# A decoder step on one core: the new tokens' blocks are chosen in the stage of the prompt's keys, and their loads are issued by two queues at constant addresses

### What does this kernel compute?

```python
q, kc, vc, ks, vs, kw, vw, gates, cb, u = mixer_inputs(h_s, *lw)
o_c, p_c = cmp_branch(q, join_pad(past_kc, kc), join_pad(past_vc, vc), pos_s, ...)   # 256 compressed keys
idx = select_blocks(p_c, pos_s)        # 8 blocks of 64 tokens: first, last two, and the 5 best by p_c
o_s = sel_branch(q, join_pad(past_ks, ks), join_pad(past_vs, vs), pos_s, idx, rel_bias)
o_w = win_attend(q, pos_s, kw_all, vw_all, k_pos, rel_bias)                           # last 512 tokens
o_att = gates[..., 0] * o_c + gates[..., 1] * o_s + gates[..., 2] * o_w

def select_blocks(p, q_pos):           # importance of a block: p summed over 4 heads and 2 compressed keys
    imp = p.reshape(B, G, R, Tq, ns, ratio).sum(axis=(2, 5))
    score = jnp.where(forced, FORCE, jnp.where(j <= cur, imp, NEG))
    _, idx = lax.top_k(score, min(TOP_N, ns))
```

### What does the change do?

The new tokens' compressed scores, softmax, ranking and block numbers move from `sample` to `prompt_keys`, among the work on the prompt's values; the loads of their small inputs move there too, to ScalarE's queue. Scores are computed directly as 64 rows: the weights are the queries, padded with zeros to 64 columns per token, the keys move, and the eight tokens accumulate in one bank. The block numbers become row numbers for 128 partitions by a small product and stay in SBUF. In `sample` both queues read seven of them per token and issue seven loads, written out for the eight tokens without a loop; ScalarE's queue loads the window keys ahead of the first token and the window values behind it, and its engine computes the window's exponential after the second token. TensorE waits for each token's loads by itself. The cached blocks and the values of both groups lie in 128 partitions, and all three branches accumulate in one bank.

```diff
+ROWS = NB * NH
+PACKED = 128 + ROWS + 128 + NB
...
 def prompt_keys(nc, d, t):
 
     with ExitStack() as ctx:
...
         sem = ctx.enter_context(semaphores(nc, "pk_"))
         vT = t["S"]
...
+        g_, tri = t["S"][0:24, 2, 0], t["S"][:, 2, 1, 0:128]
...
+        DV = ["s_cmp", "nm_cmp", "rec_cmp", "p_cmp", "pair_sum", "pages_f", "even", "odd", "gated_cmp", "imp", "top", "index", "float",
+              "plus_one", "c_v_new", "pick0", "pick1", "pick2", "pick3", "pick4", "ph1", "ph2", "phys_own", "c_pT_cmp", "rows"]
...
+        PE = ["R_cmp", "imp", "v_new", "pT_cmp", "rows"]
...
+            @block.gpsimd
+            def _(pool):
+                own = Own(pool)
...
+                own(pool.memset(qz[:], 0.0), s_z, 1)
+                pool.wait_ge(s_q, 16)
+                for g in range(2):
+                    r = slice(64 * g, 64 * g + 64)
+                    for b in range(NB):
+                        a = NH * b + 4 * g
+                        pool.tensor_copy(qz[r, b, a:a + 4], qn[r, :, b]).then_inc(s_qz, 1)
+                pool.wait_ge(s_nr, 16)
+                pool.tensor_copy(bias_c[:, 252:256], t["near"][:, 31:128:32]).then_inc(s_bc, 1)
...
+
             @block.tensor
             def _(pe):
+                pe.wait_ge(s_qz, 2 * NB)
+                for b in range(NB):
+                    mm = pe.matmul(psC[:], qz[:, b], t["kcT"][:, NCP + 256 * b:NCP + 256 * b + 256], start=(b == 0), stop=(b == NB - 1))
+                mm.then_inc(s_mm, 1)
...
+                    if q == 1:
+                        pe.wait_ge(s_dv, dv_at["pair_sum"])
+                        pe.matmul(psI[:], own4, junk[:], start=True, stop=True).then_inc(s_mm, 1)
...
+                pe.wait_ge(s_vn, 32)
+                for k in range(2):
+                    mm = pe.transpose(psN[:, k], vn[:, k], t["ident"][:])
+                mm.then_inc(s_mm, 1)
...
+                pe.wait_ge(s_dv, dv_at["phys_own"])
+                pe.matmul(psJ[:, 0:7 * NB], lead, ph8[:].rearrange("p b s -> p (b s)"), start=True, stop=True).then_inc(s_mm, 1)
 
             @block.scalar
             def _(act):
+                ld = lambda a, b, s=s_c: act.dma_start(a, b).then_inc(s, 16)
+                ld(qn[:], d["qT"][:, :, col].rearrange("r p n -> p r n"), s_q)
+                ld(t["near"][:], line(512, [1, 129]), s_nr)
+                ld(pack[:], d["rank_consts"])
+                with nc.allow_non_contiguous_dma(reason="a few values per row"):
+                    ld(pti[:], bass.AP(tensor=d["page_table"].tensor, offset=0, ap=[[NPAGE, NB], [0, NH], [1, NPAGE]]))
+                    for k in range(3):
+                        ld(gr[:, k:k + 1], bass.AP(tensor=d["gT"].tensor, offset=NH * k * NTOK + SEQ, ap=[[1, NB], [NTOK, NH], [1, 1]]))
+                    ld(half_row[:], d["half_row"])
+                for k, v in enumerate(("vs", "vw")):
+                    ld(vn[:, k], d["kvT"][KVROW[v], :, col], s_vn)
+                ld(t["bias_win"][:], line(129, [1, 512]), s_l)
+                ld(t["ksn"][:], d["kvT"][KVROW["ks"], :, col], s_l)
+                ld(t["kwn"][:], d["kvT"][KVROW["kw"], :, col], s_l)
+                act.wait_ge(s_dv, dv_at["nm_cmp"])
+                act.activation(p[:], p[:], ACT.Exp, bias=mx[:], accum_out=rsm[:]).then_inc(s_ac, 1)
...
+                dve.wait_ge(s_c, 16 * 6)
+                dve.wait_ge(s_bc, 1)
+                dve.wait_ge(s_mm, pe_at["R_cmp"])
+                step("s_cmp", dve.scalar_tensor_tensor(p[:], psC[:], SC, bias_c[:], ALU.mult, ALU.add))
+                step("nm_cmp", dve.tensor_reduce(mx[:], p[:], X, ALU.max, negate=True))
+                dve.wait_ge(s_ac, 1)
+                step("rec_cmp", dve.reciprocal(rsm[:], rsm[:]))
+                step("p_cmp", dve.tensor_scalar(p[:], p[:], rsm[:], None, ALU.mult))
+                pv = p[:].rearrange("p (j w) -> p j w", w=2)
+                step("pair_sum", dve.scalar_tensor_tensor(junk[:], pv[:, :, 0], 1.0, pv[:, :, 1], ALU.mult, ALU.add))
+                copy_v(0)
+                copy_v(1)
+                step("pages_f", dve.tensor_copy(pb2[:, :, 1], pti[:]))
+                step("even", dve.tensor_scalar(pb2[:, :, 0], pb2[:, :, 1], 2.0, None, ALU.mult))
+                step("odd", dve.tensor_scalar(pb2[:, :, 1], pb2[:, :, 0], 1.0, None, ALU.add))
+                step("gated_cmp", dve.tensor_scalar(p[:], p[:], gr[:, 0:1], None, ALU.mult))
+                dve.wait_ge(s_mm, pe_at["imp"])
+                step("imp", dve.tensor_copy(imp[:], psI[:]))
+                step("top", dve.max(top[:], imp[:, 1:127]))
+                step("index", dve.max_index(idx[:], top[:], imp[:, 1:127]))
+                for q in range(2, 8):
+                    copy_v(q)
+                step("float", dve.tensor_copy(idf[:], idx[:]))
+                step("plus_one", dve.tensor_scalar(idf[:], idf[:], 1.0, None, ALU.add))
+                dve.wait_ge(s_mm, pe_at["v_new"])
+                step("c_v_new", dve.tensor_copy(t["v_new"][:], psN))
+                blocks = pb2[:].rearrange("p a b -> p (a b)")
+                for k in range(5):
+                    step(f"pick{k}", dve.scalar_tensor_tensor(junk[:], iota, idf[:, k:k + 1], blocks, ALU.is_equal, ALU.mult,
+                                                              accum_out=ph[:, 2 + k:3 + k]))
+                step("ph1", dve.tensor_copy(ph[:, 0:1], blocks[:, 0:1]))
+                step("ph2", dve.tensor_copy(ph[:, 1:2], blocks[:, 127:128]))
...
+                step("phys_own", dve.tensor_tensor(ph8[:], every, its, ALU.mult))
...
+                dve.wait_ge(s_mm, pe_at["pT_cmp"])
+                step("c_pT_cmp", dve.tensor_copy(t["pT_cmp"][:], psP[:]))
+                dve.wait_ge(s_mm, pe_at["rows"])
+                step("rows", dve.tensor_scalar(t["block_rows"][:], psJ[:, 0:7 * NB], half_row[:], None, ALU.add))
...
+DIRECT = 8
...
-        def load_selected(eng, g):
-            with eng.Fori(0, NB) as b:
-                phys = [eng.value_load(prow[0:1, ds(b * 56 + (28 * g + s), 1)], min_val=0, max_val=d["sel_kv"].shape[0] - 1)
-                        for s in range(7)]
-                for s, v in enumerate(phys):
-                    eng.dma_start(kv[:, ds(b, 1), g, :, s + 1].rearrange("p a k n -> p (a k) n"),
-                                  d["sel_kv"][ds(v, 1), g].rearrange("a p k n -> (a p) k n")).then_inc(s_sel, 16)
...
+        blocks = d["sel_kv"].rearrange("a g p k n -> (a g p) (k n)")
+        row = lambda b, s: t["block_rows"][:, 7 * b + s:7 * b + s + 1]
+
+        def load_direct(eng, g, b):
+            first = [eng.value_load(t["block_rows"][64 * g:64 * g + 1, 7 * b + s:7 * b + s + 1], min_val=0,
+                                    max_val=blocks.shape[0] - 64) for s in range(7)]
+            for s, v in enumerate(first):
+                eng.dma_start(kv[64 * g:64 * g + 64, b, s + 1].rearrange("p k n -> p (k n)"),
+                              blocks[ds(v, 64)]).then_inc(s_direct[b][g], 16)
...
+                for b in range(DIRECT):
+                    load_direct(sp, 0, b)
+                    if b == 0:
+                        sp.wait_ge(s_z, 1)
                         for g in range(2):
...
+                            sp.dma_start(kv[64 * g:64 * g + 1, :, 0, 1], t["v_new"][:, 0, 64 * g:64 * g + 64]).then_inc(s_n, 16)
+                        sp.dma_start(wv[127:128, :, 3], t["v_new"][:, 1]).then_inc(s_n, 16)
...
+                sp.wait_ge(s_dv, dv_at["heads1"])
+                sp.dma_start(d["mixT"][0:4, :, col].rearrange("r p n -> p r n"), om[:]).then_inc(s_mo, 16)
+                sp.wait_ge(s_mo, 16)
...
                 act.dma_start(wk[:, :, 0:511], d["win_k"][:, :, 1:512].rearrange("b p n -> p b n")).then_inc(s_wl, 16)
+                for b in range(DIRECT):
+                    load_direct(act, 1, b)
+                    if b == 0:
+                        for y in range(4):
+                            n = 127 if y == 3 else 128
+                            act.dma_start(wv[0:n, :, y],
+                                          d["win_v"][:, 128 * y + 1:128 * y + 1 + n].rearrange("b p n -> p b n")).then_inc(s_wl, 16)
+                    if b == 1:
+                        exp("win", 0)
+                exp("sel", 1)
+
+            @block.tensor
+            def _(pe):
+                def done(mm):
+                    mm.then_inc(s_mm, 1)
+
+                def scores(k, b, keys, first, last):
+                    mm = pe.matmul(psR[k][:], t["qz"][:, b], keys, start=first, stop=last)
+                    if last:
+                        done(mm)
+
+                pe.wait_ge(s_dv, dv_at["new_kw"])
+                for b in range(NB):
+                    scores("win", b, wk[:, b], b == 0, b == NB - 1)
+                pe.wait_ge(s_dv, dv_at["p_win"])
                 for y in range(4):
...
+                    mm = pe.transpose(psP["win"][:, y], R["win"][:, 128 * y:128 * y + 128], t["ident"][0:ROWS, 0:ROWS])
+                done(mm)
```

(168 more changed lines are left out.)

178 lines of the change are left out of this document (31 added, 147 removed).

### What did one profiled run look like?

The page is one execution under the profiler, slowest core; times in us unless marked ns, Lnnn a source line. Parts: engine busy times, 40 slices in busy tenths (PEclk is TensorE's granted clock), DMA queues, the critical chain, the costliest instruction groups (busy, mean ns, idle before and its releaser), DMA issues. The chain is left out here.

```text
span 4221.9 us, 64417 instructions
## 1 busy us (share of the span) xinstructions
PE 3780.6 (90%) x23270; PEld 3196.3 (76%) x23270; DVE 1557.9 (37%) x3867; ACT 942.4 (22%) x2029; POOL 889.6 (21%) x1098
## 2 busy tenths in 40 slices
PE   8999997555889999893579999999999999999998
PEld 6888886554567777673568888888888888888887
DVE  4345341112666665541023223432244222432223
ACT  1000000000566666561011002210022100221012
POOL 1010101221544322210012222222122212322212
PEclk9999998777899999996579999999999999999999
DMA  4101004876554333322254555655556555555553
GB/s 169 41 16 56 21 16 139 274 245 194 155 157 135 110 95 86 88 74 61 60 173 145 152 151 161 179 152 152 152 166 175 152 152 152 172 149 151 152 152 108
DMA packets 360537, 558.03 MB, mean 132 GB/s; under 512 B 55655, under 2 KB 139424, under 8 KB 359081
## 3 DMA queue, kind: packets, MB, share of 16 engines
q1 hardware_dynamic: 311768, 494.14, 39.9%
q10 hardware_dynamic: 41481, 35.40, 2.8%
q0 software_dynamic: 7008, 24.64, 1.7%
HBM read 480.28 MB, written 78.50 MB: 132 GB/s over the span
## 5 line engine op out<-in xcount | busy, mean ns | idle before, releaser
L319 PE MATMUL ps_z<-x_gained,w_in_sb 128*128 128x257 f32 x2816 | 620.7, 380 | 20.9 <-DVE x_gained L355 20.9
L319 PEld LDWEIGHTS ps_z<-x_gained,w_in_sb 128*128 128x128 f32 x2816 | 533.1, 190 | 102.9 <-issue 21.9
L987 ACT ACTIVATE PT_pr<-ps_p 128x384 f32<-128x384 f32 (+4 forms) x576 | 256.9, 497 | 252.8 <-PE ps_p L934 228.1
L1753 PE MATMUL ps_tx<-ff,w_ring 128*128 128x257 f32 x1280 | 305.0, 380 | 7.8 <-DVE ff L1901 7.8
L1753 PE MATMUL ps_ty<-h_sums,w_ring 128*128 128x257 f32 x1280 | 304.3, 379 | 0.2 <-issue 0.2
L1753 PE MATMUL ps_ty<-ff_sums,w_ring 128*128 128x257 f32 x1280 | 304.1, 379 | 0.0
L1753 PE MATMUL ps_tx<-h_gained,w_ring 128*128 128x257 f32 x1280 | 303.3, 379 | 0.0
L1863 POOL TENSOR_TENSOR h<-h,u 128x257 f32<-128x257 f32 x192 | 135.6, 706 | 693.4 <-DVE u L1990 304.9
L1753 PEld LDWEIGHTS ps_tx<-ff,w_ring 128*128 128x128 f32 x1280 | 242.6, 190 | 44.4 <-issue 8.2
L1753 PEld LDWEIGHTS ps_ty<-h_sums,w_ring 128*128 128x128 f32 x1280 | 242.2, 189 | 36.7 <-issue 0.6
L1753 PEld LDWEIGHTS ps_ty<-ff_sums,w_ring 128*128 128x128 f32 x1280 | 242.3, 189 | 36.3
(11 more groups left out here) (293 smaller groups left out, 5548.4 us busy)
## 6 DMA issues: line engine op xcount, KB each, us to landing
w_ring<-scratch_w_sums SPq DMA_DIRECT2D x640, 256.0 KB, 2.6
w_ring<-in_w_tail SPq DMA_DIRECT2D x480, 256.0 KB, 2.6
w_blocks_pr<-in_w_tail SPq DMA_DIRECT2D x40, 1024.0 KB, 8.1
scratch_w_sums<-w_blocks_pr SPq DMA_DIRECT2D x40, 1024.0 KB, 5.4
pages<-in_cache_cmp SPq DMA_DIRECT2D x192, 128.0 KB, 3.3
pages<-in_cache_cmp ACTq DMA_DIRECT2D x192, 128.0 KB, 3.0
pages<-in_cache_cmp POOLq DMA_DIRECT2D x128, 128.0 KB, 3.9
w_in_sb<-in_w_in SPq DMA_DIRECT2D x22, 512.0 KB, 13.9
```

Source lines behind the costliest of these rows:

```text
L319: mm = pe.matmul(o, wg[:, k] if name == "g" else win[:, m, k], aT[:, c % 2, k, h * HF:(h + 1) * HF], start=(k == 0), stop=(k == KT - 1))
L987: act.activation(PT[0:rows, turn_no[x] % 3, g, 0:128 * w], tbank(k, g)[0:rows, 0:w], ACT.Copy).then_inc(s_cp, 1)
L1753: mm = pe.matmul(bank[:, 0:HF], w[:, k], b, start=(name in ("P1", "P6", "P5") and k == 0), stop=(name in ("P2", "P4", "P3") and k == 3), s ...
```

### What were the times without the change?

| what | value |
|---|---|
| time, median of 3 (lowest to highest) | 4216.57 us (4215.5 to 4218.52) |
| the profiled execution's own time | 4223.62 us |
| its span | 4221.9 us |
| mean granted TensorE clock | 0.938 |
| TensorE matmul busy | 3780.6 us, 90% of the span |
| VectorE, ScalarE, GpSimd busy | 37%, 22%, 21% |
| chain of waits that ended last | TensorE 47%, of it the tail's products 45%; VectorE 1% |
| `prompt_keys`, first load issued to last step | 1019.6 to 1036.5 us |
| `sample`, first instruction to the tail's first load | 1923.2 to 2139.2 us |
| granted clock in 1971 to 2049 us, in 2050 to 2078 us | 0.50, 0.50 |

### Did it help?

New time over old: 0.9852, so faster.

| | before | after |
|---|---|---|
| time, median (lowest to highest) | 4216.73 us (4215.5 to 4218.52), 4 runs | 4153.57 us (4149.48 to 4160.6), 4 runs |
| ratio, 95% interval | | 0.9852 [0.9835, 0.9869] |
| the profiled execution: own time, span | 4223.62, 4221.9 us | 4160.6, 4158.5 us |
| projection and compression, to the keys' first load | 1019.6 us | 1017.3 us |
| the prompt's keys, to the next stage's first load | 17.5 us | 36.3 us |

The kernel is 63 us faster by the medians. In the two profiled executions the new tokens' stage loses 75.6 us and the keys' stage gains 18.8; the code of the two other stages that got shorter, by 2.3 and 4.3 us, is unchanged. Five other kernels with the same code ran the first in 1017.7 to 1021.3 us and the prompt's attention in 869 to 882 us, so executions differ by more than that; why the one execution before took 886.1 is not shown.

The account below looks back on a forecast made before the run. The new tokens' stage, a line of small steps, bounds the tail, with ScalarE's queue setting its end: 68 us saved there less 16 given back is 52, from 4216.6 to 4164; likeliest 4163, range 4132 to 4190.

Parts of the forecast that it names:

- a line of small steps: New tokens' stage, between 1923 and 2139 us: the tail needs its result, so whatever it loses, the end gains.
- The wait for the window: New tokens' stage: ScalarE's queue waits for the window's exponential; values land about 1970, scores 8, maximum and exponential 3: 1981.
- Six tokens of loads at 8 us each, 48: New tokens' stage, ScalarE's queue after the window's exponential: six more tokens' selected loads, from 1981 to 2029.
- Selected values unchanged at 27.5: New tokens' stage, behind the last load and softmax: the selected values' products still take 27.5 us.
- Sixteen us given back in the keys' stage: Prompt's keys: value copies start some 8 us later behind the ranking, and about 8 us of added steps follow.
- 68 was forecast: New tokens' stage: its end comes at 2071 instead of 2139, 68 us saved.
- The feared end: Small loads starve, ScalarE's loads stand behind the window's values 60 us more, giving 4225; chance of slower 0.04.

### Why was the prediction right in its total, and two of its terms were not?

The forecast was 52 us less, measured were 63, inside the range of 4132 to 4190. (4216.6 less 52 is 4164.6; the forecast wrote 4164 and named 4163 as likeliest.)

**What bounds the change.** The forecast said that the new tokens' stage is a line of small steps on which the tail waits, so that all it loses the end gains. It did: the stage went from 215.9 to 140.3 us, and the tail after it kept its length, 2082.7 and 2082.8.

**The main cause.** The gain is the shorter work behind the last selected load: 90.0 us became 26.5. With the scores of all tokens and the other branches' sums put behind the last load again, 27.6 us of work came back there, the stage was 28.8 us longer and the kernel took 4190.2 us. In that kernel the scores took 9.2 us where they had been 27.5, so 18.3 us come from their new form, with the queries as weights and the keys moving. The selected values give 13.7: with their products in one corner of the array after the other the kernel took 4166.5 us. A shorter softmax and fewer steps to the tail give the last 4.

The loads themselves end only 12.1 us earlier in the stage, though they start 43 us earlier. With both queues held until the window had landed, 45 us into the stage, they ended at the same place and the kernel took 4151.7 us against 4153.6, so the early start, for which the ranking was moved, earned nothing. With the late start some 10 of the 12 us come from faster issue: undisturbed, a token's seven reads and loads take a queue 8.2 to 8.8 us, where they took 10.0 to 10.4.

**The wait for the window.** The forecast said that ScalarE's queue sets the end, that the window's values land some 47 us into the stage, crawling at about 21 GB/s, and that the exponential comes at 58. Measured: 47.2 and 57.5. The cause it did not name: the last part of the values covers 127 partitions, and with 112 and 15 instead the window was there at 19.7 us, its exponential started at 30.3, and the kernel took 4126.9 us, 27 less. The Trainium skill, DMA: Bandwidth & Descriptors, section "Why a DMA increments its semaphore by 16 and not by 1", says that a transfer is spread over the largest number of engines up to 16 that divides its slowest dimension, so 127 partitions go on one, 112 on 16 and 15 on 15; the two runs agree. One issue behind these values took 25.7 us. It cost nothing: the queue was free again 47.8 us into the stage, and its next loads had to wait for the exponential at 57.5 anyway.

**Six tokens of loads at 8 us each, 48.** Mis-sized: 56.3 us, from the exponential's start to the end of the last issue. Five of the tokens took ScalarE's queue 8.2 to 8.7 us each; one, from 2009.5 to 2024.0, took 14.5. In that stretch SyncE's queue, done with its own loads, had put the 4 MB of window stores beside them. With the loads started late, so that the stores came after them, the 42 loads took 47.0 us instead of 52.5, and with the window in 112 and 15 partitions, where the stores met the last token instead, it was that token that slowed. That the stores are the cause rests on these coincidences; no run moved them alone.

**Selected values unchanged at 27.5.** This is the step that failed, and the largest miss: 13.8 us. The forecast took over the rate of the old products, all of which used partitions 0 to 63 and 64 columns of the array. The new ones alternate between partitions 0 to 63 and 64 to 127, on both sides. With one group after the other they took 27.1 us again, at the same clock of 0.50 and with the same 244 ns for one instruction. That order also has neighbours add to the same place in the bank, which is not tested by itself. The Trainium skill, TensorEngine Tiling (Array Packing), section "Key Properties", says that different tiles of the array can load weights and multiply in parallel; the two runs agree.

**Sixteen us given back in the keys' stage.** Nearly right: 18.8. The value copies start 11 us later relative to the stage and not 8, mainly through 6.3 us of score products at a mean granted clock of 0.58, and 8 us of steps among and behind them make up the rest. The ranking put back into the new tokens' stage returned the keys' stage from 36.5 us to 18.1 and lengthened the other by 3.6, in a kernel whose loads waited for the window. With the window there at 19.7 us the early start may well pay, since the loads then start 4.6 us into the stage and the ranking, put back, has its block numbers only at 24.1; no run tests this.

**The sum.** In the stage 68 was forecast and 75.6 measured: 13.7 more from the values and 1.6 from a shorter softmax, less 8.3 for the loads; the rest is small terms and rounding. With 2.8 more in the keys' stage and 6.6 us of difference in stages that the change does not touch, 52 becomes 63. Two misses of opposite sign hid each other in part, so that the total came this near is partly luck. The feared end, 60 us more for ScalarE's loads and a slower kernel, did not come: its loads did stand behind the window's values, for 25.7 us and off the path.

### What carries over to other kernels?

When a chain of loads is started earlier, look for what the same queue waits for further on: here it was an exponential that needed one transfer of 127 partitions, and that took away all that a 43 us earlier start could bring. Read the end of a stage backward from the last load, and move under the loads' cover what does not need the last one, here 28 us of work; then look at the form of what stays, which gave 36 more. Moving work to another stage costs its full length there if that stage is a chain too, so test first whether the place it leaves was the one being waited for.

### What did the runs show of the hardware that was not expected?

- Small float32 products of 64 by 64 weights and 4 moving columns, the shape in both kernels, take 106 ns each (27.1 us for 256 instructions) in one corner of the array and 54 ns (13.8 us) when neighbours alternate between two opposite corners, although the profile gives 244 ns for one instruction in either case. The duration of one instruction does not show this; the length of the chain does. In the slow order neighbours also add to the same place in the bank, in the fast one they do not; no run tests that by itself.
- One issue can hold its queue for long: the issue of a 32 KB load took 25.7 us behind the window's values, where the median is 0.49. On the other queue, at the same time, 28 issues went through in about 30 us. With the last part of the values in 112 and 15 partitions no issue of these loads took over 1.3 us. That the queue was full is a reading; no row shows it.
- Loads slowed where another queue's stores ran beside them: with the window in 112 and 15 partitions, 4 MB of stores from one queue ran at 314 to 320 GB/s while the other issued the last selected blocks, five of its seven issues took about 1.2 us and not 0.49, and the wait for the blocks was 13.4 us, where it had been 6.3 for the token before.
